# Hybrid decoder layer on eight cores: the first group's work reordered, and the first rotary partner made by a permutation matmul

### What is the reference?

```python
h = rms_norm(x, norm_w)                       # x: 2048 tokens x 1024, per core
a_q, a_k, a_v, a_gate, b_q, b_k, b_v, b_gate, b_low, m_a, m_b = split(h @ w_in)
def rope(x, positions):                       # half = 32, float32
    ang = positions[..., None] * 10000 ** (-arange(half) / half)
    x1, x2 = x[..., :half], x[..., half:]
    return concat([x1 * cos(ang) - x2 * sin(ang), x2 * cos(ang) + x1 * sin(ang)])
q, k = rope(a_q), rope(a_k)                   # 16 query heads, 2 key heads, of 64
o_a = sliding_window_attention(q, k, a_v, sinks) * silu(a_gate)     # window 128
o_b = rms_norm(gated_linear_attention(b_q, b_k, b_v, log_a)) * silu(b_gate)
merged = sigmoid(m_a) * (o_a @ w_a) + sigmoid(m_b) * (o_b @ w_b)
out = rms_norm(x + merged @ w_out, final_norm_w)
```

### What does the change do?

For the first unit of queries and the keys of group 0, the partner is made on TensorE: a float32 matmul with a 128 x 128 permutation (swap_f) puts it in PSUM, and VectorE adds it there to the product with the cosine. The transfers and GpSimd's additions for these two are gone; all others stay. On VectorE the input scaling h(0), h(1) comes ahead of the angles; the second half of the angles, with its three sines on ScalarE, moves into the first attention slots. The dense units of group 0 change places, the weights ga1 are asked for ahead of ma0 and no longer behind GpSimd's rotary additions, and the second half of the positions is loaded after the partner of the second q unit. The stores of h to scratch start at group 2.

```diff
@@ dense_order, first group
-            o += [("Q", 2), ("KV", 1), ("GA", 0), ("Q", 3), ("MA", 0), ("GA", 1), ("MA", 1)]
+            o += [("Q", 2), ("GA", 0), ("KV", 1), ("GA", 1), ("MA", 0), ("Q", 3), ("MA", 1)]
@@ tensor_program
+            def swap_first():
+                e.wait_ge(s["v_rqB"], 1)
+                for j in range(2):
+                    m = e.matmul(ps67[:, 512 * j:512 * j + 512], lhsT=swap_f, rhs=RQB[:, 2 * j:2 * j + 2, :], start=True, stop=True)
+                m.then_inc(s["p_swap"], 1)
+                e.wait_ge(s["v_rkB"], 1)
+                e.matmul(pk4[:, 0:256], lhsT=swap_f, rhs=RKB, start=True, stop=True).then_inc(s["p_swap"], 1)
             hT(0)
             hT(1)
             Q(0)
             KV(0)
             hT(2)
+            swap_first()
+            scores(0)
             Q(1)
             hT(3)
-            scores(0)
...
@@ vector_program
             var(0)
-            angles_a(0)
             e.wait_ge(s["dnw"], 16)
             h(0)
             var(1)
             h(1)
+            angles_a(0)
             angles_b(0)
-            angles_a(1)
             var(2)
             h(2)
             rope_q(0)
             kv(0)
+            e.wait_ge(s["p_swap"], 1)
+            e.wait_ge(s["v_rqA"], 1)
+            e.tensor_tensor(out=TQ[:, 0:4, :], in0=ps67[:].rearrange("p (c t) -> p c t", c=4), in1=RQA, op=ALU.add
+                            ).then_inc(s["g_T"], 1)
+            e.wait_ge(s["p_swap"], 2)
+            e.wait_ge(s["v_kv"], 1)
+            e.tensor_tensor(out=KT[:, 0:256], in0=pk4[:, 0:256], in1=RKA, op=ALU.add).then_inc(s["g_K"], 1)
             var(3)
             h(3)
-            angles_b(1)
             rope_q(1)
...
                     if k < 63:
                         mask(k + 1)
+                    if k == 0:
+                        angles_a(1)
+                    elif k == 1:
+                        angles_b(1)
@@ scalar_program
-            hT(3)
-            e.wait_ge(s["v_tab"], 22)
-            e.activation(out=tt[1], in_=tt[3], func=AF.Sin)
-            e.activation(out=tt[0], in_=tt[3], func=AF.Sin, scale=-1.0)
-            e.activation(out=tt[5], in_=tt[4], func=AF.Sin).then_inc(s["a_tab"], 1)
...
+                    if k == 3:
+                        e.wait_ge(s["v_tab"], 22)
+                        e.activation(out=tt[1], in_=tt[3], func=AF.Sin)
+                        e.activation(out=tt[0], in_=tt[3], func=AF.Sin, scale=-1.0)
+                        e.activation(out=tt[5], in_=tt[4], func=AF.Sin).then_inc(s["a_tab"], 1)
                     if sl == 0:
-                        if g > 0:
+                        if g == 0:
+                            hT(3)
+                        else:
                             tanh_ga(2 * g)
@@ gpsimd_program
             wload("ga", 0)
             rs(2)
+            wload("ga", 1)
+            rs(3)
             wload("ma", 0)
-            rot_q(0)
-            rs(3)
-            rot_k(0)
-            wload("ga", 1)
             rot_q(1)
@@ sync_program
             x_load(2)
+            x_load(3)
+            swap_q(1)
             e.dma_start(out=pos_in[1].bitcast(I32), in_=pos[1]).then_inc(s["dpos1"], 16)
-            x_load(3)
-            swap_q(0)
-            swap_k(0)
             x_load(4)
-            swap_q(1)
             x_load(5)
-            h_store(0)
-            e.wait_ge(s["a_tab"], 3)
-            for i, k in enumerate((5, 1, 0)):
-                e.dma_start(out=tabs[i], in_=tt[k]).then_inc(s["dtab"], 16)
...
-                if g + 1 < NG:
-                    h_store(g + 1)
+                if g == 2:
+                    h_store(0)
+                if g >= 2:
+                    h_store(g - 1)
```

More of the change, by code:

```diff
@@ L32 @@
     "dys0 dys1 dyl0 dyl1 dxb0 dxb1 dst0 dst1 "
-    "p_hT p_Q p_KV p_GA p_MA p_YA p_sc p_pv p_oT p_LOW p_GK p_QE p_KE p_V p_GB p_MB p_YB p_OUT "
+    "p_hT p_swap p_Q p_KV p_GA p_MA p_YA p_sc p_pv p_oT p_LOW p_GK p_QE p_KE p_V p_GB p_MB p_YB p_OUT "
     "p_att p_kT p_o p_inc p_ob "
@@ L208, in build @@
         ones_f, maskc_f, maskp_f, ident_f = F0[:, 0:128], F0[:, 128:256], F0[:, 256:384], F0[:, 384:512]
+        swap_f = F0[:, 512:640]
         setup = WS[4][:].rearrange("p u k c -> p (u k c)").bitcast(F32)
@@ L284, in Q @@
                     weights("q", u)
-                if q == 0:
-                    e.wait_ge(s["a_hT"], 2)
+                if q in (0, 2):
+                    e.wait_ge(s["a_hT"], q + 2)
                 features(("Q", q), WS[0][:, u], hr(g), "p_Q")
@@ L509, in tensor_program @@
                             GA(2 * g)
-                        else:
-                            Q(2)
                     elif sl == 1:
@@ L517, in tensor_program @@
                         else:
-                            KV(1)
+                            Q(2)
                         if last:
@@ L535, in tensor_program @@
                         else:
-                            Q(3)
+                            KV(1)
                     elif sl == 4:
                         oT(g, 1)
-                        if g > 0:
-                            GA(2 * g + 1)
-                        else:
-                            MA(0)
+                        GA(2 * g + 1)
                         if 0 < g < NG - 1:
@@ L552, in tensor_program @@
                         else:
-                            GA(1)
+                            MA(0)
                         if last:
@@ L559, in tensor_program @@
                             MA(2 * g + 1)
-                        elif g > 0:
+                        else:
                             Q(2 * g + 3)
@@ L691, in rope_q @@
                     e.wait_ge(s["a_tab"], 2)
-                if q > 0:
-                    e.wait_ge(s["dsw"], 64 * q)
+                if q == 1:
+                    e.wait_ge(s["p_swap"], 1)
+                elif q > 1:
+                    e.wait_ge(s["dsw"], 64 * (q - 1))
                 e.tensor_tensor(out=RQB, in0=p, in1=sin, op=ALU.mult).then_inc(s["v_rqB"], 1)
@@ L701, in kv @@
                 e.wait_ge(s["p_KV"], g + 1)
-                if g > 0:
-                    e.wait_ge(s["dswk"], 64 * g)
+                if g == 1:
+                    e.wait_ge(s["p_swap"], 2)
+                elif g > 1:
+                    e.wait_ge(s["dswk"], 64 * (g - 1))
                 e.tensor_tensor(out=RKB, in0=p[:, 0:256], in1=CS[:, g % 2, 1, :], op=ALU.mult).then_inc(s["v_rkB"], 1)
@@ L944, in vector_program @@
                             silu_a(2 * g)
-                        else:
-                            rope_q(2)
                     elif sl == 2:
@@ L950, in vector_program @@
                         else:
-                            kv(1)
+                            rope_q(2)
                     elif sl == 3:
@@ L955, in vector_program @@
                     elif sl == 4:
-                        if 0 < g < NG - 1:
+                        if g == 0:
+                            kv(1)
+                        elif not last:
                             rope_q(2 * g + 2)
                     elif sl == 5:
[L959 to L962, removed]
+                        silu_a(2 * g + 1)
                         if 0 < g < NG - 1:
@@ L967, in vector_program @@
                             y_a(2 * g - 1)
-                        else:
-                            silu_a(1)
                     elif sl == 7:
@@ L1237, in scalar_program @@
                     elif sl == 4:
[L1238 to L1241, removed]
+                        tanh_ga(2 * g + 1)
                         if last:
@@ L1251, in scalar_program @@
                         if g == 0:
-                            tanh_ga(1)
+                            tanh_ma(0)
                         if last:
@@ L1315, in rot_q @@
                 e.wait_ge(s["v_rqA"], q + 1)
-                e.wait_ge(s["dsw"], 64 * (q + 1))
+                e.wait_ge(s["dsw"], 64 * q)
                 if g > 0:
@@ L1322, in rot_k @@
                 e.wait_ge(s["v_kv"], g + 1)
-                e.wait_ge(s["dswk"], 64 * (g + 1))
+                e.wait_ge(s["dswk"], 64 * g)
                 e.tensor_tensor(out=KT[:, g * 256:(g + 1) * 256], in0=RKA, in1=RKS, op=ALU.add).then_inc(s["g_K"], 1)
@@ L1368, in gpsimd_program @@
             e.tensor_copy(out=ident[:], in_=ident_f)
+            for b in range(2):
+                e.tensor_copy(out=swap_f.rearrange("p (a b c) -> p a b c", a=2, b=2)[:, :, b, :],
+                              in_=ident_f.rearrange("p (a b c) -> p a b c", a=2, b=2)[:, :, 1 - b, :])
             for r in range(2):
@@ L1557, in sync_program @@
                     swap_k(g + 1)
+                    if g == 0:
+                        e.wait_ge(s["a_tab"], 3)
+                        for i, k in enumerate((5, 1, 0)):
+                            e.dma_start(out=tabs[i], in_=tt[k]).then_inc(s["dtab"], 16)
                     if 2 * g + 7 < NBLK:
@@ L1572, in sync_program @@
```

(1 more changed line is left out.)

### Where does the old version spend its time?

One profiled execution on the slowest core, in us unless ns is written; L12 is line 12 of the kernel. 1 busy time (PEld: TensorE's weight loads), 2 busy tenths in 40 slices (PEclk: granted clock), 3 DMA queues, 4 the chain that ended last, 5 costly groups with the idle time before them and its releaser, 6 DMA issues.

```text
span 756.3 us, 16405 instructions; the slowest of 8 cores (750.6 to 756.3 us)
## 1 busy us (share of the span) xinstructions
PE 688.5 (91%) x6320; PEld 548.9 (73%) x6320; DVE 430.9 (57%) x682; ACT 274.3 (36%) x419; POOL 186.3 (25%) x152
## 2 busy tenths in 40 slices
PE   0618799999999999999999999999999999999993
PEld 0516688888888888886987858778587685876961
DVE  5545657676768777663554464454644545554453
ACT  2232343434343434235332453324532236232321
POOL 3024101112111111120141421504215043160420
PEclk9959799999999999999999999999999999999997
DMA  9999922328632223189985014121130120302113
GB/s 198 192 188 237 185 71 78 112 78 172 169 113 78 85 78 112 51 179 177 178 175 103 22 35 126 44 73 54 42 126 16 41 87 15 127 15 70 57 42 139
DMA packets 33194, 78.28 MB, mean 103 GB/s; under 512 B 4475, under 2 KB 7163, under 8 KB 33118
## 3 DMA queue, kind: packets, MB, share of 16 engines
q1 hardware_dynamic: 22142, 55.54, 24.3%
q0 software_dynamic: 10976, 21.69, 18.3%
HBM read 71.91 MB, written 17.56 MB: 118 GB/s over the span
## 4 chain that ended last, share of the span: by engine, by line
PE 81%; DVE 5%; issue 5%; DMA 4%; ACT 3%; POOL 1%; DVEq 0%; SPq 0%; POOLq 0%; ACTq 0%
PE bigB L260 27%; PE bigA L260 27%; PE bigA L270 7%; PE bigB L270 6%; PE ps L311 2%; DMA ws<-w_units 2%; PE pk L323 2%; DMA r<-r 1%; PE tp L334 1%; PE ps L464 1%; PE tp L487 1%; PE pk L478 1%; PE ps L466 1%; DVE r L637 1%; PE tp L278 1%
## 5 line engine op out<-in xcount | busy, mean ns | idle before, releaser
L260 PE MATMUL bigB<-hR,ws 128*128 128x256 bf16 x1568 | 184.7, 277 | 0.1
L260 PE MATMUL bigA<-hR,ws 128*128 128x256 bf16 x1504 | 174.7, 275 | 4.6 <-DMA ws<-w_units 4.6
L260 PEld LDWEIGHTS bigB<-hR,ws 128*128 128x128 bf16 x1568 | 154.3, 100 | 22.8 <-issue 2.4
L260 PEld LDWEIGHTS bigA<-hR,ws 128*128 128x128 bf16 x1504 | 146.8, 99 | 25.6 <-issue 6.5
L1085 ACT ACTIVATE ra<-ps 128x1024 bf16<-128x1024 f32 x60 | 61.3, 1022 | 84.5 <-PE ps L311 84.5
L1319 POOL TENSOR_TENSOR ra<-r 128x1024 bf16<-128x1024 f32 x16 | 37.6, 2349 | 149.4 <-DMA r<-r 149.4
L260 PE MATMUL bigA<-GR,ws 128*128 128x256 bf16 x544 | 62.2, 273 | 2.6 <-DVE r L794 1.0
L260 PEld LDWEIGHTS bigA<-GR,ws 128*128 128x128 bf16 x544 | 52.6, 98 | 9.9 <-issue 3.8
L717 DVE TENSOR_TENSOR ra<-ra,maskF 128x1024 bf16<-128x1024 bf16 x60 | 52.1, 869 | 11.4 <-ACT ra L1085 11.4
L260 PE MATMUL bigB<-GR,ws 128*128 128x256 bf16 x480 | 54.8, 272 | 1.5 <-DVE GR L744 0.8
L260 PEld LDWEIGHTS bigB<-GR,ws 128*128 128x128 bf16 x480 | 46.5, 98 | 7.7 <-issue 2.1
(11 more groups left out here) (170 smaller groups left out, 1035.2 us busy)
## 6 DMA issues: line engine op xcount, KB each, us to landing
ws<-w_units POOLq DMA_DIRECT2D x18, 1024.0 KB, 17.1
x<-x SPq DMA_DIRECT2D x27, 512.0 KB, 4.1
r<-r SPq DMA_DIRECT2D x64, 128.0 KB, 2.3
out<-x SPq DMA_DIRECT2D x15, 512.0 KB, 4.8
hscr<-hR SPq DMA_DIRECT2D x8, 512.0 KB, 2.9
yscr<-ys SPq DMA_DIRECT2D x16, 256.0 KB, 2.6
hR<-hscr SPq DMA_DIRECT2D x8, 512.0 KB, 3.4
ys<-yscr SPq DMA_DIRECT2D x16, 256.0 KB, 2.6
```

The source lines that it names most:

```text
L260: m = e.matmul(p[:, c * 256:(c + 1) * 256], lhsT=w[:, k, c * 128:(c + 1) * 128], rhs=src[:, k, :], start=(k == 0), stop=(k == 7))
```

### How long did it take before?

| | us |
|---|---|
| median of 3 runs (lowest, highest) | 777.95 (755.93, 835.64) |
| the profiled execution, slowest core | 757.88 |
| its span | 756.3 |
| TensorE matmul busy | 688.5 (91%) |
| VectorE, ScalarE, GpSimd busy | 430.9, 274.3, 186.3 |
| TensorE busy from 0 to 100 us | 53.8 |
| TensorE busy from 160 to 700 us | 532.4 of 540 |

### What did the forecast say?

The prediction took the first 100 us, where TensorE starves for inputs, as the bound. First mask 12 us sooner, later costs and savings offsetting, first PV of group 1 12 us sooner (near 85 us): 745 us, range 735 to 756.

### What happened to the run time?

New time over old: 0.9943, so faster.

| | before | after |
|---|---|---|
| median of all runs, us (runs) | 757.0 (5) | 751.65 (5) |
| median of those that the ratio uses, us (runs) | 755.93 (3) | 751.65 (5) |
| profiled execution, slowest core | 757.88 | 751.65 |
| its span | 756.3 | 750.1 |
| TensorE matmul busy | 688.5 | 691.0 |

The ratio of after to before is 0.9943, with a 95% interval of 0.9923 to 0.9963: the kernel is faster by 0.6%, about 4.3 us. 745 us had been forecast. The time lies inside the stated range, but the gain is about a third of the forecast 12 us.

A forecast was written before the change was run, and what follows sets the result against it.

The forecast's parts named there:

- a microsecond by which the first group ends sooner is one of the whole: After the first 100 us TensorE is nearly always busy, so time won in the first group shortens the whole equally.
- the start of the slots: Group 0: scores of slot 0 near 35 us, first mask near 41.5 us instead of 53.7, 12 us sooner.
- a better order of units and less DMA traffic save some of the waits in slots 3 to 7: Group 0, slots 3 to 7: unsized savings set against VectorE standing at the second angles until about 50 us.
- this net give-back: Between first mask and first PV of group 1: late positions against slot savings, the lead staying 12 us.
- The rival that saturated DMA engines would only move the wait: Late positions, x(4) and MA weights land 10 us later, slots 1 to 3 stall; about 757 or 773 us.

### Why was the prediction wrong?

**The main cause of the measured outcome.** Making the first rotary partner on TensorE and taking the second angles off the path brought the first attention work forward by 12 us, as forecast. The change then gave most of it back, because it asks for the second half of the positions only at 41.9 us, behind another transfer, and places the angles that need them into the first attention slots: VectorE stood 7.71 us until they came, TensorE 5.89 us behind it. With the positions loaded early and nothing else touched, the kernel took 744.81 us, a ratio of 0.9849 (0.9816 to 0.9882) to before, where the change has 0.9943 (0.9923 to 0.9963): 7 us. The wait itself is only part of them: in the profiles the fifth PV came 4.6 us sooner and the first output unit of group 1 8.5 us, and the stretch between the two is where the sines below cost as well.

**Right: a microsecond by which the first group ends sooner is one of the whole.** The median over the cores of the start of the first output unit of group 1 came 3.9 us sooner and the span was 3.8 us shorter. With the positions early it was 12.4 and 12.1 us.

**Right: the start of the slots.** The first mask was forecast near 41.5 us, from 53.72, and came at 40.30 (the slowest cores). The float32 matmuls, allowed 1 to 3 us, took 1.94 and 0.59 us, VectorE's addition 1.23 us as estimated.

**Wrong: "a better order of units and less DMA traffic save some of the waits in slots 3 to 7", which was to pay for the late positions.** The prediction saw that the positions would come near 50 us (they came at 51.28), but set that wait against savings for which it had no row. The lead, 12.0 us at the first PV, was about 5.8 us at the third (with a KV unit counted that before had done by then) and 5.2 us at the first PV of group 1, where 12 were forecast: the slots behind the wait saved nothing. The term that was mis-sized is this net give-back: zero in the sum, 6.8 us measured there.

**Missed: the sines.** The prediction put no price on the three sines that moved in between the exponentials. ScalarE loads a table before and after them, 1.28 us each, and the next exponential started 2.1 us after the PV ahead of it. With copies in their place, which need no table (and leave the later groups without their sines), it was 0.8 us, and the kernel took 745.88 us, a ratio of 0.9864 (0.984 to 0.9888), 6 us below the change. The delay of 1.4 us pushed a mask under GpSimd's rotary addition on four cores: 2.39 us instead of 0.68 on the slowest. There the input scaling behind it took 2.14 us instead of 1.28, and the next dense unit, at a lower granted clock after TensorE's waits, 5.20 us instead of 3.66. On the other four cores the scaling itself ran beside the addition and took 3.37 us. With copies neither happened on any core. That the collision costs more than the loads is seen on single cores: with the order changed, the sines in place and the partner made by transfers, seven cores had the collision and took 28.0 to 28.8 us from the fifth PV to the first output unit of group 1; the one without took 23.9, and all cores but one with copies 22.9. With the positions early as well it took 741.86 us, 0.9811 (0.979 to 0.9832). The two causes share part of the same loss, and once the positions are early the sines cost 2.9 us by the medians' ratio, with overlapping intervals.

**Missed: where GpSimd's addition falls in group 1.** In the change the lead falls from 5.2 us at the first PV of group 1 to 3.9 us at the unit after the next. On the slowest core the mask between them took 2.85 us from 91.31, with GpSimd's rotary addition running from 91.28 for 2.34 us; the other cores have the same, 2.82 us and more. The kernel before has this collision too, with masks of 1.87 to 2.83 us on all eight cores, but ahead of the first PV, while a dense unit of 4.6 to 6.0 us keeps TensorE at work. With the positions early no core has it between the two, and the step takes 5.6 us (80.1 to 85.7), not 6.8. No run moved that addition alone, but the cores of one run differ: with the copies one core has a scaling beside it there (3.38 us) and takes 6.7 us for the step, the other seven 5.5.

**What the parts do by themselves.** The permutation matmul alone brought the first PV from 51.7 to 43.6 us and the kernel nothing: 0.9996 (0.9983 to 1.0008). The partner of the third q unit, still transferred, was then 21.5 us on its way, and TensorE stood 7.1 us for it. With the stores of h and the tables taken out of its way it was there 11.4 us sooner and the kernel took 748.93 us, 0.9904 (0.9885 to 0.9922). The rest of the change without the matmul gave 0.9972 (0.996 to 0.9984). So the matmul pays only when the queue behind it is cleared, and the late stores are shown to clear it; what the new order of the units does without the rest was not tried.

**Left open.** The rival that saturated DMA engines would only move the wait did not hold for the positions. It held for the permutation matmul alone, where the next partner's transfer came late. With the positions early TensorE still stands 3.7 us at the fourth PV, for a VectorE that works without a gap from 43 to 58 us, the second angles among it. Some 2 us of that are one operation of the angles: it took 2.47 us from 48.39 with GpSimd's addition running from 48.24 for 2.33 us, where the change has 0.43 us for it. Nothing was run on that, and none on the sines kept but moved elsewhere.

### What carries over to other kernels?

When a change takes one wait out of a start-up that fills the DMA queues, look up when each load of the next steps is asked for, not only how long it takes: more than half of a lead of 12 us was lost behind a 256 KB load issued at 41.9 us, and in another form a lead of 8 us at one partner behind 1.75 MB of stores that nobody needed yet. A saving without a row must not pay for a cost that has one. And work moved into a pipelined loop is priced with what it delays and with what it will then run beside: here a delay of 1.4 us on ScalarE cost up to 6, most of it by pushing VectorE under GpSimd's addition.

### What did the runs show of the hardware?

- A VectorE mask with two inputs in SBUF took 0.68 us by itself. Started at 70.37 us, with GpSimd's addition at work from 69.88 for 2.34 us, it ended at 72.76, half a microsecond after GpSimd; the mask of 2.85 us from 91.31 ended at 94.16, GpSimd's addition beside it at 93.62. The Trainium skill, "SBUF — State Buffer", section "SBUF: two separate sides", says that the two engines share a pair of ports, which whichever starts first holds for the whole instruction, against a VectorE operation with two inputs in SBUF if GpSimd's reads SBUF too; the trace agrees, with 2.39 us against 0.68.
- A table load took 1.28 us, and the sine after it started 1.30 us after the load did. The Trainium skill, "ScalarE: Activation LUTs", section "What ACT_TABLE_LOAD costs", gives about 1283 ns for the load and about 1380 ns more for a drain. The load agrees; the second part isn't seen between these rows, and the measured rows decide.
- A float32 permutation of 1024 columns took 1.94 us. At the bf16 rate of the unit that followed, 3.65 us for 32 matmuls of 256 columns, 1024 columns take 0.46 us: float32 cost 4.3 times as much, both at a granted clock of 1.00.
- The same four transfers of 128 KB, issued at 52.3 us, landed after 21.5 us with 1.75 MB of stores on their queue ahead of them and after 10.2 us without.
